# FFN1's last chunk, the norm sums ahead of it and the conv half: two blocks on one core, with side work moved between engines and in time

**Profile.** One profiled execution on the slowest core, in us unless ns is written; L12 is line 12 of the kernel. 1 busy time (PEld: TensorE's weight loads), 2 busy tenths in 40 slices (PEclk: granted clock), 3 DMA queues, 4 the chain that ended last, 5 costly groups with the idle time before them and its releaser, 6 DMA issues.

```text
span 2557.7 us, 60840 instructions
## 1 busy us (share of the span) xinstructions
PE 2493.8 (98%) x25641; PEld 2384.4 (93%) x25641; DVE 1662.6 (65%) x2142; ACT 1209.3 (47%) x1446; POOL 82.9 (3%) x79
## 2 busy tenths in 40 slices
PE   8999999999999999999999999998999999999997
PEld 7988999999999999999898889898999999999996
DVE  6766667666666666668755646566766656666666
ACT  5646545545454544446533343245544444444444
POOL 2000001000000000004000000001000000000000
PEclk9999999999999999999999999999999999999999
DMA  7544545655555565555533333345555555555553
GB/s 213 168 141 141 157 160 174 197 186 183 185 182 183 178 196 179 183 172 167 152 110 102 109 93 108 106 138 164 185 186 180 189 186 183 183 186 182 187 182 122
DMA packets 397817, 420.54 MB, mean 164 GB/s; under 512 B 15406, under 2 KB 372498, under 8 KB 397522
## 3 DMA queue, kind: packets, MB, share of 16 engines
q1 hardware_dynamic: 397170, 416.46, 52.5%
q10 hardware_dynamic: 496, 1.84, 0.2%
HBM read 416.14 MB, written 2.10 MB: 164 GB/s over the span
## 4 chain that ended last, share of the span: by engine, by line
PE 91%; DVE 5%; ACT 2%; issue 1%; SPq 0%; DMA 0%; ACTq 0%; DVEq 0%
PE psum L2357 26%; PE psum L2358 24%; PE psum L2359 24%; PE psum L2371 3%; PE psum L2372 3%; PE psum L2373 3%; PE psum L2796 2%; DVE w_lo L1264 2%; ACT w_hi L691 1%; PE psum L2969 1%; DVE act_lo L1302 0%; PE psum L2926 0%; PE psum L3000 0%; PE psum L2904 0%; PE psum L2585 0%
## 5 line engine op out<-in xcount | busy, mean ns | idle before, releaser
L2357 PE MATMUL psum<-act_hi,w_hi 128*128 128x256 f32 (+3 forms) x4752 | 1364.3, 287 | 24.8 <-DVE act_lo L1302 13.2
L2358 PE MATMUL psum<-act_lo,w_hi 128*128 128x256 f32 (+3 forms) x4752 | 1338.7, 282 | 0.0
L2359 PE MATMUL psum<-act_hi,w_lo 128*128 128x256 f32 (+3 forms) x4752 | 1335.2, 281 | 0.0
L691 ACT ACTIVATE w_hi<-raw 128x1024 fp32r<-128x1024 f32 x788 | 830.5, 1058 | 1042.5 <-PE psum L2359 918.5
L1264 DVE TENSOR_TENSOR w_lo<-raw,w_hi 128x1024 fp32r<-128x1024 f32 x788 | 969.3, 1239 | 521.6 <-ACT w_hi L691 521.0
L2357 PEld LDWEIGHTS psum<-act_hi,w_hi 128*128 128x128 f32 x4752 | 893.9, 188 | 41.6 <-DVE act_lo L1302 15.1
L2358 PEld LDWEIGHTS psum<-act_lo,w_hi 128*128 128x128 f32 x4752 | 895.1, 188 | 3.6 <-issue 2.2
L2359 PEld LDWEIGHTS psum<-act_hi,w_lo 128*128 128x128 f32 x4752 | 895.4, 188 | 0.0
L2357 PE MATMUL psum<-ff_hi,w_hi 128*128 128x256 f32 x640 | 181.7, 284 | 6.3 <-DVE resid L1285 3.3
L2358 PE MATMUL psum<-ff_lo,w_hi 128*128 128x256 f32 x640 | 180.6, 282 | 0.0
L2359 PE MATMUL psum<-ff_hi,w_lo 128*128 128x256 f32 x640 | 180.5, 282 | 0.0
(11 more groups left out here) (394 smaller groups left out, 1881.6 us busy)
## 6 DMA issues: line engine op xcount, KB each, us to landing
raw<-in_w_in SPq DMA_DIRECT2D x188, 512.0 KB, 3.8
raw<-in_w_up SPq DMA_DIRECT2D x176, 512.0 KB, 3.6
raw<-in_w_down SPq DMA_DIRECT2D x176, 512.0 KB, 3.6
raw<-in_w_gate_up SPq DMA_DIRECT2D x176, 512.0 KB, 3.5
raw<-in_w_out SPq DMA_DIRECT2D x64, 512.0 KB, 3.5
x_rows<-in_x SPq DMA_DIRECT2D x8, 256.0 KB, 5.8
out_x<-out_rows SPq DMA_DIRECT2D x8, 256.0 KB, 2.2
raw<-in_w_in SPq DMA_DIRECT2D x4, 384.0 KB, 3.4
```

Of the source, the lines that this page charges most:

```text
L691: act.activation(w_hi[:, slot], raw[:, slot], ACT.Copy).then_inc(S["hi_done"], 1)
L2357: pe.matmul(out_, wh, xh, start=first and r == 0, stop=False)
L2358: pe.matmul(out_, wh, xl, start=False, stop=False)
L2359: mm = pe.matmul(out_, wl, xh, start=False, stop=last and r == RK - 1)
```

**Timings so far.**

| what | value |
|---|---|
| time, median of 3 runs | 2562.14 us (2561.93 to 2566.41) |
| profiled execution, its own time | 2559.77 us |
| its span | 2557.7 us |
| TensorE busy | 2493.8 us (98%) |
| VectorE busy | 1662.6 us (65%) |
| ScalarE busy | 1209.3 us (47%) |
| GpSimd busy | 82.9 us (3%) |
| chain that ended last | TensorE 91%, VectorE 5%, ScalarE 2% |
| granted TensorE clock, whole span | 0.995 |
| granted clock, 1140 to 1145 us | 0.87 |
| granted clock, 1145 to 1150 us | 0.78 |
| granted clock, 1120 to 1140 and 1150 to 1160 us | 1.00 |
| one unit in FFN1 at full pace (casts started at 1118.29, 1121.09, 1123.90 us) | 2.81 us |
| GpSimd adds of squares ahead of FFN1 | 397.93 (2.67), 421.18 (2.64), 424.98 (2.56), 427.62 (1.35), 429.06 (1.60) us |
| one `act_lo` tile by VectorE, median of 64 | 0.48 us |
| a VectorE product of taps, four in a row | 1.91 us |

**Computes.**

```python
x = x + concat(attn, ssm) @ w_out             # block 1: out1
h = rms_norm(x, norm2_w)                      # "n1"
u = causal_dwconv(h @ w_up, ffn_conv_w, ffn_conv_b)   # FFN1: 3 taps, bias
u_gate, u_val = split(u)                      # 5632 columns each
x = x + (silu(u_gate) * u_val) @ w_down

n = rmsnorm(h, g_pre_mix)                     # "n2"
z = n @ w_in                                  # in2
y_conv = gate_b * causal_dwconv_2(gate_c * hx, conv_w)
y_rwkv = rwkv7_group(...)                     # a recurrence, 12 iterations here
h = h + rmsnorm(concat(y_conv, y_rwkv) @ w_out, g_post_mix)      # out2
gate, up = split(rmsnorm(h, g_pre_ffn) @ w_gate_up)              # FFN2
f = (silu(causal_dwconv_2(gate, conv_ffn)) * up) @ w_down
h = h + rmsnorm(f, g_post_ffn)
```

**Modification.** There are four edits. In the last chunk of both FFNs (`last=True`) the first taps and other taps of the four gate tiles move up to the time of the value columns' up products; for FFN1, silu comes ahead of the value tiles' taps, and VectorE does the value tiles' taps after the first two down leaves. The squares of "n1" are added by VectorE in place of GpSimd: two of the adds under the last out1 products, the others between the `w_lo` subtractions of FFN1's second group; ScalarE squares later and first casts all act_hi tiles. Last, the first conv half's split waits for the last in2 group's first unit alone (`LAST_UNIT_0`, `uo - 3`), not for the whole group.

```diff
--- before.py
+++ after.py
@@ -395,6 +395,7 @@
 
         return next(s for s, (a, b) in enumerate(LOOP_ROWS) if b >= 4 * n + 4)
 
+    LAST_UNIT_0 = unit_end(4 * len(LOOP_IN2) - 4)
     BEFORE_LOOP = 7
     HI_SLOT = {n: unit_end(n - 4) + 1 for n in range(8, 4 * len(LOOP_IN2) + 4)}
     LO_SLOT = {n: unit_end(n - 4) + 2 for n in range(8, 4 * len(LOOP_IN2) + 4)}
@@ -596,8 +597,6 @@
             pool.memset(M["upto"][:], 1.0).then_inc(S["made"], 1)
             made[0] += 1
             select(M["upto"][:], M["upto"][:], [[1, P]], ALU.is_ge, 0.0, 0, -1)
-
-            sum_squares("n1", M["squares2"], T1)
 
             sum_squares("n2", M["squares3"], T2)
 
@@ -903,11 +902,16 @@
                 if d < 4:
                     act.wait_ge(S["evicted"], g0 + 9 + d)
                     norm_tiles("n1", c_norm2, M["squares2"], d, TC1)
+                elif d == 6:
+                    act.wait_ge(S["evicted"], g0 + 14)
+                    square("n1", resid, M["squares2"], 2, TC1)
 
             act.wait_ge(S["unit_used"], u + 32)
-            for d in range(4, 8):
-                act.wait_ge(S["evicted"], g0 + 9 + d)
-                norm_tiles("n1", c_norm2, M["squares2"], d, TC1)
+            for k in range(8, KD):
+                act.wait_ge(S["evicted"], g0 + 9 + k // 2)
+                act.activation(act_hi[:, k, TC1], resid[:, k, TC1], ACT.Identity,
+                               scale=col(c_norm2 + k)).then_inc(S["norm_hi"], 1)
+            square("n1", resid, M["squares2"], 3, TC1)
 
             def ffn(name, norm, lead, cc, cb, vals, ending):
 
@@ -937,7 +941,7 @@
                         act.wait_ge(S["unit_used"], u_down)
                     act.activation(dst[:], M["ff"][:], ACT.Copy).then_inc(S["ff_ffhi"], 1)
 
-                def while_up(i, v):
+                def while_up(i, v, last=False):
 
                     hi_group(v)
 
@@ -947,7 +951,12 @@
                     silu(i - 1)
                     hi_group(v + 8)
                     product_hi(i - 1, v, M["ff_hi"])
-                    hi_group(v + 12)
+                    hi(v + 12, 0)
+                    if last:
+                        act.wait_ge(S["evicted"], gp * i - (gp - 6) + g0)
+                        first_taps(i, range(4))
+                    for j in range(1, 4):
+                        hi(v + 12 + j, j)
 
                 if lead:
                     rstd_root(norm, T1 + lead)
@@ -964,15 +973,21 @@
                     hi_group(v + 20)
                 i = FCH - 1
                 w = u + 24 * i + 8
-                while_up(i, w - 16)
-
-                hi_group(w)
-                act.wait_ge(S["evicted"], gp * i - (gp - 8) + g0)
-                first_taps(i, range(4))
+                while_up(i, w - 16, last=True)
+
+                hi(w, 0)
+                hi(w + 1, 1)
+                if vals:
+                    silu(i)
+                hi(w + 2, 2)
+                hi(w + 3, 3)
+                if vals:
+                    act.wait_ge(S["evicted"], gp * i - (gp - 8) + g0)
+                    first_taps(i, range(4, nt))
                 hi(w + 4, 0)
-                first_taps(i, range(4, nt))
                 hi(w + 5, 1)
-                silu(i)
+                if not vals:
+                    silu(i)
                 for k in range(2, 5):
                     hi(w + 4 + k, k % 4)
                 product_hi(i, None, M["last_hi"])
@@ -1115,9 +1130,9 @@
 
             def first_conv_hi():
 
-                yield from until(LAST_ROWS + 1)
+                yield from until(LAST_UNIT_0 + 1)
                 act.wait_ge(S["cv_done"], 2)
-                act.wait_ge(S["unit_used"], uo)
+                act.wait_ge(S["unit_used"], uo - 3)
                 conv_hi(slice(0, 4))
 
             side = [kk_roots(), gn_roots(), first_conv_hi()]
@@ -1303,6 +1318,23 @@
                         out=act_lo[:, k, tc], in0=resid[:, k, tc], scalar=col(c + k),
                         in1=act_hi[:, k, tc].bitcast(F32), op0=ALU.mult, op1=ALU.subtract,
                     ).then_inc(S["norm_lo"], 1)
+
+            def add_squares(name, sq, T, j):
+
+                dve.wait_ge(*norm_at(name, "sq", j + 1))
+                if j > 1:
+                    dve.wait_ge(*norm_at(name, "add", j - 1))
+                dve.tensor_tensor(sq[:, 0:4, 0:T], sq[:, 0:4, 0:T], sq[:, 4:8, 0:T], ALU.add) \
+                    .then_inc(S["norm_add"], 1)
+
+            def fold_squares(name, sq, T):
+
+                dve.wait_ge(*norm_at(name, "add", 3))
+                dve.tensor_tensor(sq[:, 0:2, 0:T], sq[:, 0:2, 0:T], sq[:, 2:4, 0:T], ALU.add) \
+                    .then_inc(S["norm_add"], 1)
+                dve.wait_ge(*norm_at(name, "add", 4))
+                dve.tensor_tensor(ss_part[:, 0:T], sq[:, 0, 0:T], sq[:, 1, 0:T], ALU.add) \
+                    .then_inc(S["norm_add"], 1)
 
             def norm_pair(name, c, tc, d):
 
@@ -1645,6 +1677,8 @@
                 out1_half(u + 18 + 2 * d, d % 2, slice(2 * d, 2 * d + 2), u + 20 + 2 * d)
                 if 1 <= d <= 4:
                     norm_pair("n1", c_norm2, TC1, d - 1)
+                elif d in (5, 6):
+                    add_squares("n1", M["squares2"], T1, d - 4)
             for d in range(4, 8):
                 norm_pair("n1", c_norm2, TC1, d)
 
@@ -1715,7 +1749,10 @@
                     lo_group(v + 8)
                     product(i - 1)
                     leave_up(v, 1)
-                    lo_group(v + 12)
+                    for j in range(4):
+                        lo(v + 12 + j, j)
+                        if last and j in (1, 2):
+                            taps(i, 2 * j - 2, 2)
                     product_lo(i - 1, M["ff_hi"], M["ff_lo"])
                     leave_up(v, 2)
                     lo_group(v + 16)
@@ -1729,7 +1766,12 @@
                     lo_group(u + 16)
                     leave(u + 16, 3, up[:, 6:8, 0:T], T)
                 else:
-                    lo_group(u + 4)
+                    lo(u + 4, 0)
+                    add_squares(norm, M["squares2"], T, 3)
+                    lo(u + 5, 1)
+                    fold_squares(norm, M["squares2"], T)
+                    lo(u + 6, 2)
+                    lo(u + 7, 3)
                     rstd_of(norm, T, D, EPS)
                     leave_up(u, 0)
                     for j in range(2, 4):
@@ -1746,12 +1788,12 @@
                         downs_leave(v + 16, d)
                 i = FCH - 1
                 w = u + 24 * i + 8
-                while_up(i, w - 16)
+                while_up(i, w - 16, last=True)
 
                 for d in range(8):
                     downs_leave(w, d)
-                    if 2 * d < nt:
-                        taps(i, 2 * d, 2)
+                    if vals and d < 2:
+                        taps(i, 4 + 2 * d, 2)
                     elif d == 4:
                         product(i)
                     elif d == 5:
@@ -2138,7 +2180,7 @@
 
             def first_conv_lo():
 
-                yield from until(LAST_ROWS + 1)
+                yield from until(LAST_UNIT_0 + 2)
                 conv_lo(0, slice(0, 4))
 
             side = [scan_inputs(), convs(), group_norms(), first_conv_lo()]
```

**Estimate beforehand.** TensorE was taken to bound the kernel everywhere (98% busy), so only its waits and slow stretch could be won: 4.7 + 0.7 + 2.3 + 1.8 = 9.5 us, taken as 9, giving 2553.2 us, range 2550.5 to 2557.0.

**Outcome.** New time over old: 0.9955, so close to no change.

The changed kernel takes 2551.20 us (median of 6 runs, 2549.95 to 2555.91) against 2562.55 us (6 runs, 2559.82 to 2566.41): a ratio of 0.9955, interval 0.9944 to 0.9967, or 11.35 us between the medians. The profiled execution took 2550.83 us, its span is 2549.1 us.

A forecast was written before the change was run, and what follows sets the result against it.

The forecast's parts named there:

- FFN1's last chunk: Four units before the last chunk's first product take 11.24 us, not 15.97; waits and slow stretch go: about 4.7 us.
- FFN2: In FFN2's last chunk one TensorE wait of 0.67 us goes, taken as 0.7 us.
- out2's begin: The 1.90 us ahead of out2 goes once the first conv half's split moves up, shortening VectorE's queue: about 1.8 us.
- FFN1's begin: Without GpSimd eight act_lo tiles take about 3.9 us, not 7.53; waits of 1.15 and 0.63 us go: 2.3 us.
- the waits of 0.8 and 0.5 us: In FFN1's last chunk, 0.81 and 0.46 us stay, since the value tiles' taps still follow the first two leaves.
- The slow clock in that chunk: FFN1's last chunk: the stretch with the granted clock at 0.78 to 0.87 should go, counted within 4.7 us.
- New waits: Allowance for new small waits, no place named: the 9.5 us sum was taken as 9.
- The path to no gain: VectorE's longer queue makes TensorE wait anew, 8 to 11 us, time 2563; chance of within 0.2% was 0.10.

The follow-up runs named there:

- the norm sums alone: Kernel before with only the adds of n1's squares moved from GpSimd to VectorE: 2560.06 us against 2563.61, ratio 0.9990.

**Why the prediction was right, and which terms were not.**

It forecast 2553.2 us (2550.5 to 2557.0), 9 us faster; measured were 2551.20 us and 11.35 us. The main cause is the one it gave: TensorE lost its waits on VectorE and ScalarE at four places, and the work moved met room. That accounts for 10.8 us of the 11.35. Its terms missed in both directions, so part of the nearness of the total is luck: 0.5 us too much for FFN1's last chunk, 1.5 us or more too little for FFN2's, up to 0.9 too little for out2's begin, and 0.5 set aside for nothing. The last-chunk edits alone gave a ratio of 0.9976, the norm sums alone 0.9990, the conv half alone 0.9986; their product is 0.9952, the whole change 0.9955 (0.9944 to 0.9967). Each of the three has an interval of 0.0010 to either side, and by the bare medians they would be 0.9985, 0.9986 and 0.9988, product 0.9959, so the times show that the parts add up to within some 4 us (an estimate from these intervals), no more. In the traces the gains are 4.16 us in FFN1's last chunk, 2.44 in FFN2, 2.34 at FFN1's begin and 1.9 at out2's begin, 10.8 in all, against the first trace of the kernel before.

- **FFN1's last chunk: mechanism right, 4.7 us forecast, 4.16 measured.** VectorE had eight tiles' taps under eight down units, so that a unit of 2.81 us came every 3.56 us, and one cast of ScalarE stood behind silu, which cost one wait of 2.03 us. With silu alone moved behind one more cast the stretch fell from 26.28 to 24.71 us, with the gate tiles' taps moved too to 22.1. That the waits of 0.8 and 0.5 us would stay was right. The missing half microsecond is the pace: the four units that were to take 11.24 us took 11.80, and 0.18 of it was a wait.
- **The slow clock in that chunk paid nothing.** The prediction counted its removal within the 4.7 us. In the kernel before, 1140 to 1150 us ran at granted clocks of 0.87 and 0.78 in one trace; in a second trace of it, and with the conv half alone, the same place ran at 1.00. The stretch took 26.28, 26.27 and 26.28 us: TensorE at half clock used up time that it would have waited for VectorE's chain.
- **FFN2: 0.7 us forecast, 2.2 to 2.4 measured.** This was the term that was mis-sized. The prediction priced one wait, 0.67 us for a leave at 2512.86 us, and passed over the next, 1.25 us at 2521.73 us ahead of the transposes of the residual, whose PSUM banks ScalarE empties late, since its copies stand behind silu and what follows it. TensorE before:

```profile
2512.86 0.50 PE L2371 MATMUL psum<-w_hi,ff_hi 128*128 128x512 f32 x1 [0.67 <-DVE mixed L1285]
...
2521.73 2.12 PE L2719 MATMUL psum<-ident,resid 128*128 128x128 f32 x16 [1.25 <-ACT out_rows L995]
```

  Both are gone after. ScalarE before and after, in FFN2's last chunk (silu is the `conv<-conv` row):

```profile
2508.33 1.06 ACT L930 ACTIVATE conv<-conv 128x1024 f32<-128x1024 f32 x1 [6.18 <-DVE conv L1669]
2509.30 2.94 ACT L691 ACTIVATE w_hi<-raw 128x1024 fp32r<-128x1024 f32 x3
...
2517.30 1.06 ACT L938 ACTIVATE last_hi<-ff 128x1024 fp32r<-128x1024 f32 x1 [5.07 <-DVE ff L1679]
```

```profile
2495.77 1.05 ACT L934 ACTIVATE conv<-conv 128x1024 f32<-128x1024 f32 x1
...
2508.33 1.06 ACT L942 ACTIVATE last_hi<-ff 128x1024 fp32r<-128x1024 f32 x1 [4.07 <-DVE ff L1713]
```

  Before, ScalarE sat 6.18 us in front of silu, and then three casts, `last_hi` and three more casts stood ahead of its copies out of PSUM. FFN2 as a whole begins 6.16 us earlier after (1778.93 against 1785.09), so of the 12.6 us between the two silu rows 6.4 are silu's own, and of the 9.0 us between the two `last_hi` rows 2.8. The cause is that wait of ScalarE, with the casts behind it. The change ends it by moving the gate tiles' taps, for which silu waits, and leaves silu where it stood in FFN2's queue. With silu one cast later and no tap moved both waits of TensorE went too, and from VectorE's last leave of up products to ScalarE's first cast behind those copies it took 26.84 us in place of 29.03; the whole change has 26.79.
- **FFN1's begin: 2.3 us forecast, 2.34 measured.** Eight `act_lo` tiles fell from 7.53 to 3.25 us (3.9 forecast) and both waits went. With three GpSimd adds on memory that nothing else used put beside them, on the kernel with the norm sums alone moved, they took 7.43 us again and TensorE waited 5.42 us, so the cause is GpSimd's adds at the same time, not ScalarE's order. By the Trainium skill, page SBUF — State Buffer, section Who interferes with whom, a VectorE instruction with two SBUF inputs contends with a GpSimd instruction that reads SBUF, and the port pair that they share is an exclusive lock. The trace agrees: single tiles stood for 2.60 and 2.62 us in the kernel before, the length of one GpSimd add (2.56 to 2.64), against 0.48 elsewhere. The first of them, on VectorE, and the add beside it:

```profile
421.49 2.60 DVE L1302 SCALAR_TENSOR_TENSOR act_lo<-resid,par,act_hi 128x256 fp32r<-128x256 f32 x1
421.18 2.64 POOL L568 TENSOR_TENSOR squares<-squares 128x1024 f32<-128x1024 f32 x1 [20.58 <-ACT squares L712]
```

- **Out2's begin: 1.8 us forecast, 1.9 to 2.7 measured.** With the conv half's split alone moved, out2's third unit came 7.96 us behind the last state products; in the kernel before it came 9.85 us behind them in one trace and 10.44 in another, and 10.4 to 10.6 in the others without this edit. The split of 1.22 us fitted in a gap of VectorE inside the recurrence, and VectorE's queue ahead of the second half was shorter by it and by the 0.66 us that VectorE had sat idle ahead of it. The prediction had no term for the clock here: behind the 1.90 us wait the granted clock over 10 us was 0.83 in five of six traces without this edit, and 1.00 in the one from which the prediction was made.
- **New waits: 0.5 us set aside, none found** over 0.2 us, beyond those of before, at the four places. The path to no gain, that VectorE's longer queue would make TensorE wait, did not come.
- **What no term had** is the rest of the time between the waits: from the last chunk of FFN1 to out2 the first trace of before took 521.4 us, its second 522.4, the change 523.4, and kernels with only parts of the change 523.7 to 528.2. Most of the clock's slow stretches lie at the same three places (behind the waits of 3.48 and 2.35 us near 1250 and 1265 us, and some 380 us into the stretch): the first trace of before has only the last, the change the first two. Which of them come, and how long they last, differs, and two kernels with parts of the change have one elsewhere. Such a stretch is worth as much as the smallest edit here, so the part kernels are told apart by their stretches and not by one span.

**What to carry to other kernels.**

Look for the phase that ends a pipeline: its side work has half the units to hide under, so put a cast that the matmuls need ahead of an activation that waits (by itself this gave 2.19 of 2.24 us in FFN2, and 1.57 of 4.17 in FFN1), and then move what depends only on the first half of its inputs up beside the second half. An add given to an idle engine is not free if it holds up the one that feeds TensorE (2.60 us in place of 0.48 for a tile here); check the mean time of the neighbour's instructions while it runs. For edits worth 0.1%, cut the trace at fixed instructions and compare stretches, in more than one trace, and look at the granted clock of each stretch before its length is put down to the edit.

**What the runs showed of the hardware.**

- With GpSimd adds back to back the two engines take turns: with three adds in a row VectorE's subtraction stood for 3.43 us, and the next two tiles for 2.57 and 2.56, one instruction to each add; the second add took 3.22 us, the others 2.48 and 2.40; then the tiles ran at 0.48 us each. In the kernel before GpSimd paused for 1.17 us between two adds, and three tiles ran in the pause. VectorE's own add of the same 128x1024 elements takes 1.22 us, GpSimd's 2.56.
- A slow stretch of TensorE's clock (1.2 in place of 2.4 GHz) can cost nothing, when another engine's chain sets the end of the stretch: 26.28 us with and without it. It costs where TensorE itself sets the pace: at out2's begin the third unit came 9.85 us behind the state products at full clock, and 10.4 to 10.6 us at a granted clock of 0.83.
- Whether it comes differs between executions of one kernel: behind a wait of 3.48 us the 60 us from 1240 us on were granted 1.00 in one trace of the kernel before and 0.97 in another. By the Trainium skill, page TensorE: Matmul & The Clock Gate, section What's actually happening, the same kernel shows differing numbers of slow matmuls at its start from run to run; the two traces show such a difference in mid-kernel.
